# Feed-forward norm of a decoder trunk: its factors made with tokens on partitions and spread by products, with three neighbouring orders changed

## The chip, the cores and the metric

The kernel runs on one core of a Trainium2 chip, as one program in one launch. The metric is the device time of that program in microseconds. Five engines work beside each other, each through its own list of instructions, and meet through semaphores: TensorE (PE; its weight loads are shown apart as PEld), VectorE (DVE), ScalarE (ACT), GpSimd (POOL) and SyncE (SP), which issues DMAs.

## The reference

One inference step of a two-layer decoder for 1024 prompt tokens and 8 x 4 sample tokens (1056 token columns together), model width 1024, all in float32. Layer 0 mixes by sparse attention and a gated recurrence, layer 1 by causal mean pooling. What the change touches is what follows in both layers:

```
def rmsnorm(x, w):
    return x * rsqrt(mean(x * x, axis=-1) + 1e-6) * w

x = x + swiglu(rmsnorm(x, ffn_norm[i]), w_up[i], w_down[i])     # hidden width 2816
gate = sigmoid(rmsnorm(x, ple_norm[i]) @ w_ple_gate[i])
x = x + (p[i] @ w_ple[i]) * gate
```

The mean of the norm runs over the 1024 channels of a token, so the norm has one factor for each token. Outputs are the final rows and the caches.

## The kernel before, in words

The residual stream lies transposed in SBUF as `k.xT`: 8 depth tiles of 128 channels on the partitions by 1056 tokens on the free axis. The stage before leaves in `k.total` (128 by 1056), for each partition, the sum of the squares over the 8 depth tiles; what is missing is the sum over the 128 partitions.

`ffn_embedding` (L2284) runs once for each layer. Its matmuls keep float32 accuracy by splitting both operands into a high part (rounded to float32r) and a low part (the rest), and `three_pass` (L2099) multiplies high by high, high by low and low by high. ACT makes high parts (`high`, `b_highs`, `t_high_of`), DVE the low parts (`low`, `b_lows`, `t_low`).

**The norm (before).** PE multiplies an all-ones 128 x 128 matrix by `k.total` in three groups of 352 tokens (`sum_squares`, L2504), which leaves each token's sum on every partition. ACT takes the square root of the three groups into `gate[:, 0, :]` (`root`, L2663), DVE inverts the 1056 columns (`invert`, L2843). `make_exact(d)` (L2846) then multiplies a depth tile of `k.xT` by the channel weights and by these factors, in two halves of 528 tokens. `b_highs(d)` and `b_lows(d)` split the halves.

**The first unit of the feed-forward part.** `plain(0)` and `plain(4)` (L2507) are products of the first gate block and the first up block with the normed tokens. Each has two depth halves `kh` of 96 matmuls of 264 tokens (4 depth tiles x 2 column tiles x 2 token halves x 2 chunks x 3 passes). `plain(0)` waits for each depth tile through `b_ready`, and for each `kh` for its split weights through `ready`; four blocks of weights have three slots (`slot`, L2360), so `plain_high(3)` waits for the first block to be used. `plain(4)` writes the same eight PSUM bank halves, so it waits until SiLU has read them (`silued`, three parts). While `plain(0)` runs, DVE also makes the sums of operands that the later units need (L2970 to L2976), each 2112 columns wide, and after these the low part of weight block 5 (`plain_low(5)`, L2978), for which `plain(4)` waits as well.

**The later units** use seven products instead of eight: `body` (L2537 on PE), in a loop. Weight sums for them are made by `sums` (L2862): two subtractions or additions of 512 columns each on DVE. Before the loop PE waits for `made`, counted up by L2993 and L2994, which multiply the two halves of the first unit out of the PSUM banks. On DVE `sums(raws[0])` stands ahead of these two.

The order on each engine is written out by hand; nothing reorders it. An engine's instruction that waits holds all that stand behind it.

Of the kernel before, what the change touches and what calls it, by code (L numbers as in the profile page):

```python
# [13 lines left out]
P = 128  # L14
D = 1024
SEQ = 1024
BD, TD = 8, 4
NS = BD * TD
# [2265 lines left out]
def ffn_embedding(k, ctx, block, layer):  # L2284
# [28 lines left out]

    ws = k.sb(ctx, "w_split", [P, 6 * BLOCK], F32R)
    raws = [flat[:, 0:W_COLS], k.sb(ctx, "w_raw", [P, W_COLS])[:]]

# [8 lines left out]
    with ExitStack() as norm:  # L2325
# [10 lines left out]
    (e_made, b_high, b_ready, t_made, t_high, t_ready, ssq, rooted) = k.sems(  # L2336
        ctx, "e_made", "b_high", "b_ready", "t_made", "t_high", "t_ready", "ssq", "rooted")
    (ple_high_made, ple_ready, h_high, h_ready, squared, summed) = k.sems(
        ctx, "ple_w_high", "ple_w_ready", "h_high", "h_ready", "squared", "summed")
# [162 lines left out]
    def _(pe):  # L2502
# [4 lines left out]
        def plain(first):  # L2507

            for kh in range(2):
                pe.wait_ge(ready, first + 2 * kh + 2)  # L2510
                for d in range(4):
                    if first == 0:
                        pe.wait_ge(b_ready, 2 * (4 * kh + d + 1))
                    for i in range(2):
                        for t in range(2):
                            for c in range(2):
                                m = three_pass(pe, ps[:, 2 * PLAIN_SET[i, t] + c, 0:CHUNK], slot_tiles(first + 2 * kh + i, d),
                                               operand_rows(B[kh, t], d), c, (kh, d) == (0, 0), (kh, d) == (1, 3), CHUNK)
                        if d == 3:
                            m.then_inc(used, 1)  # L2520
# [71 lines left out]

        for g in range(2):
            sum_squares(g)
        pe.wait_ge(rooted, 1)
        sum_squares(2)
        pe.wait_ge(rooted, G)
        plain(0)
        pe.wait_ge(silued, 3)
        plain(4)  # L2600
# [38 lines left out]
        ple_gate(0, 0, range(DEPTHS, KD)).then_inc(ple_gate_done, 1)  # L2639
        pe.wait_ge(rooted, G + 1)  # L2640
        sum_squares(2)
# [15 lines left out]
    def _(act):  # L2657
# [19 lines left out]
        def body(t, e, last=False):  # L2677
# [55 lines left out]
            prepare(19)  # L2733

        plain_high(0, 0, 0)
        plain_high(1, 1, 0)
        plain_high(2, 0, 1)
        for g in range(G):
            root(g, g + 1, gate[:, 0, :])
        for d in range(6):  # L2740
            b_highs(d)
# [7 lines left out]
        act.wait_ge(t_made, 1)  # L2749
        t_high_of(T1, unsplit(T1, 1))  # L2750
        act.wait_ge(used, 3)
        plain_high(5, 1, 0)
# [53 lines left out]
        for g in range(G):  # L2806
            root(g, G + g + 1, rstd)

# [23 lines left out]
    def _(dve):  # L2832
# [12 lines left out]

        def make_exact(d):  # L2846
            for t in range(2):
                cols = slice(t * HALF, (t + 1) * HALF)
                dve.scalar_tensor_tensor(exact(d, t), k.xT[:, d, cols], weight[0][:, d:d + 1], gate[:, 0, cols],
                                         ALU.mult, ALU.mult).then_inc(e_made, 1)  # L2850
# [107 lines left out]

        for n, (i, kh) in enumerate(((0, 0), (1, 0), (0, 1))):
            plain_low(n, i, kh)  # L2960
        invert(0, gate[:, 0, :])
        make_exact(0)
        for d in range(1, KD):
            make_exact(d)
# [18 lines left out]
        t_low(2, T3, unsplit(T3, 1))  # L2983
        t_low(3, T4, E[1, 0])
        dve.wait_ge(high_made, 9)
        low(8, product_source(raws[0], 0), True)
        dve.wait_ge(high_made, 10)
        low(9, product_source(raws[0], 1), True)
        dve.wait_ge(landed[0], 16)
        sums(raws[0])  # L2990
        dve.wait_ge(used, 8)
# [63 lines left out]
        split_p(NT)  # L3055
        invert(G, rstd)

# [324 lines left out]
```

## Time and profile before

| what | value |
|---|---|
| median of three timed runs | 3121.63 us (3120.18 to 3129.04) |
| profiled execution, its own time | 3125.15 us |
| its span, first to last instruction | 3123.4 us |
| mean granted TensorE clock | 0.956 |
| busy PE, DVE, ACT | 2860.1, 1968.8, 980.5 us |

The 1.75 us between the profiled time and the span lie around the program. Times in the rows further down are in microseconds from the start of the span. The feed-forward stage of layer 0 begins at 1226.0 and that of layer 1 at 2208.9. In a timeline row the first number is the start, the second the time to the end of the last of the merged instructions, xN their count, and the brackets tell how long the engine was idle before and what ended that. A granted clock of 1.00 is 2.4 GHz and 0.50 is 1.2 GHz.

### The profile page before, as it was taken

The page shows a single profiled execution, that of the slowest core. Times are in us where ns is not written, and L with a number is a line of the kernel's source. Part 1 is how long each engine was busy: PE and PEld are TensorE (multiplying, and loading weights), DVE is VectorE, ACT ScalarE, POOL GpSimd, SP SyncE. Part 2 cuts the span into 40 slices and gives each one's busy share as a digit, 9 for nine tenths or more (in the row PEclk, how much of TensorE's full clock was granted, in tenths as well). Part 3 has the DMA queues.
Part 4 walks back from the last instruction along what each step waited for, and adds up shares of the span by engine and source line. Part 5 has one row for each costly group of instructions (what it writes and reads, how often), then busy time and mean ns, then how long its engine had stood idle before and what let it go on. Part 6 is the DMA issues. An engine that isn't in the chain of part 4 may idle for free. (4 is left out here: it accounts for less than half of the span.)

```text
span 3123.4 us, 46600 instructions
## 1 busy us (share of the span) xinstructions
PE 2860.1 (92%) x18492; PEld 2431.4 (78%) x18492; DVE 1968.8 (63%) x2687; ACT 980.5 (31%) x1644; POOL 476.5 (15%) x486
## 2 busy tenths in 40 slices
PE   6999999899689878999999999894799999999898
PEld 5853444465477567999999999793699999999898
DVE  4699969975577544655555555648855555555653
ACT  3213431242366322322232222421322322223322
POOL 3242345656442130000000000000000000000000
PEclk9999999999899888999999999896899999999999
DMA  6401110466411131111111111111011111111111
GB/s 202 153 25 55 58 47 15 144 203 190 143 45 36 55 117 34 41 55 42 55 42 55 55 41 54 36 34 41 27 44 53 55 43 54 45 52 55 48 39 71
DMA packets 157733, 207.53 MB, mean 66 GB/s; under 512 B 14582, under 2 KB 118686, under 8 KB 157517
## 3 DMA queue, kind: packets, MB, share of 16 engines
q1 hardware_dynamic: 142549, 154.17, 15.5%
q0 software_dynamic: 14976, 50.35, 5.3%
q8 instruction: 159, 2.61, 0.3%
q14 instruction: 49, 0.40, 0.0%
HBM read 182.00 MB, written 22.71 MB: 66 GB/s over the span
## 5 line engine op out<-in xcount | busy, mean ns | idle before, releaser
L2103 PE MATMUL ps<-operands,w_split 128*128 128x264 f32 x7488 | 924.4, 286 | 41.2 <-DVE operands L2856 19.1
L2103 PEld LDWEIGHTS ps<-operands,w_split 128*128 128x128 f32 x7488 | 920.3, 190 | 46.0 <-issue 38.9
L2103 PE MATMUL ps<-hidden,w_split 128*128 128x352 f32 x3168 | 534.6, 330 | 6.9 <-DVE hidden L2879 6.9
L2103 PEld LDWEIGHTS ps<-hidden,w_split 128*128 128x128 f32 x3168 | 526.6, 191 | 7.3 <-DVE hidden L2879 7.3
L2876 DVE TENSOR_TENSOR xT<-xT,ps 128x1056 f32<-128x1056 f32 x176 | 220.7, 1254 | 178.9 <-PE ps L2103 173.7
L374 PE MATMUL ps<-w_chunk,hT 128*128 128x512 f32 (+1 forms) x720 | 318.4, 596 | 0.0
L374 PEld LDWEIGHTS ps<-w_chunk,hT 128*128 128x128 f32 (+1 forms) x720 | 127.0, 181 | 171.1 <-issue 166.7
L2834 DVE TENSOR_TENSOR w_split<-hT,w_split 128x512 fp32r<-128x512 f32 x176 | 121.1, 690 | 169.6 <-ACT w_split L2659 166.5
L2834 DVE TENSOR_TENSOR w_split<-w_raw,w_split 128x512 fp32r<-128x512 f32 x168 | 116.1, 691 | 153.6 <-ACT w_split L2659 150.2
L2659 ACT CAST w_split<-hT 128x512 fp32r<-128x512 f32 x176 | 108.8, 620 | 322.2 <-PE ps L2103 317.8
L2659 ACT CAST w_split<-w_raw 128x512 fp32r<-128x512 f32 x168 | 104.3, 621 | 316.1 <-PE ps L2103 316.1
L2897 DVE TENSOR_TENSOR hT<-ps,hT 128x528 f32<-128x528 f32 x120 | 84.9, 708 | 112.6 <-PE ps L2103 112.6
L2690 ACT COPY hT<-ps 128x528 f32<-128x528 f32 x120 | 72.1, 601 | 249.0 <-PE ps L2103 244.3
L2040 PE MATMUL ps<-hT,w_gate_tile 128*128 128x352 f32 x384 | 128.6, 464 | 0.0
L402 ACT ACTIVATE raw<-ps 128x512 f32<-128x512 f32 (+2 forms) x61 | 33.4, 548 | 285.0 <-PE ps L374 285.0
L2103 PE MATMUL ps<-h_split,ple_w_split 128*128 128x352 f32 x576 | 98.2, 332 | 2.9 <-DVE ple_w_split L3007 2.9
L2103 PEld LDWEIGHTS ps<-h_split,ple_w_split 128*128 128x128 f32 x576 | 95.8, 195 | 4.0 <-DVE ple_w_split L3007 3.5
L2103 PE MATMUL ps<-mix_split,w_out_split 128*128 128x352 f32 x576 | 98.9, 330 | 0.0
L580 DVE TENSOR_SCALAR_CACHE_REDUCE score_hits<-xT,threshold 128x384 uint8<-128x384 f32 (+2 forms) x108 | 95.0, 941 | 1.9 <-issue 0.4
L2103 PEld LDWEIGHTS ps<-mix_split,w_out_split 128*128 128x128 f32 x576 | 94.2, 193 | 0.1
L2040 PEld LDWEIGHTS ps<-hT,w_gate_tile 128*128 128x128 f32 x384 | 66.6, 190 | 35.2 <-issue 11.7
L2103 PE MATMUL ps<-h_split,w_split 128*128 128x352 f32 x576 | 93.8, 322 | 0.0
(404 smaller groups left out, 4010.6 us busy)
## 6 DMA issues: line engine op xcount, KB each, us to landing
hT<-in_w_up SPq DMA_DIRECT2D x22, 1024.0 KB, 6.0
w_raw<-in_w_up SPq DMA_DIRECT2D x22, 1024.0 KB
hT<-in_w_down SPq DMA_DIRECT2D x12, 1024.0 KB
w_chunk<-in_w_in SPq DMA_DIRECT2D x5, 2048.0 KB, 8.8
w_raw<-in_w_down SPq DMA_DIRECT2D x10, 1024.0 KB
hT<-in_w_ple_gate SPq DMA_DIRECT2D x16, 512.0 KB, 3.9
xT<-in_x_prompt SPq DMA_DIRECT2D x8, 512.0 KB, 4.8
w_gate_tile<-in_w_in SPq DMA_DIRECT2D x8, 512.0 KB, 4.9
```

Of the source, the lines that this page charges most:

```text
L374: m = pe.matmul(ps[0:n, j % 4, 0:width[c]], hT[:, d, r * P:r * P + n], weights(i)[:, d, 0:width[c]], start=d == 0, stop=d == KD - 1)
L402: act.activation(dst, src, ACT.Silu if c == "bg" else ACT.Copy).then_inc(taken, 1)
L580: dve.tensor_scalar(self.hit(i), mask_of(self.k, i), self.cand[:, n:n + 1].bitcast(F32), None, op, ALU.add, accum_out=self.count[:, n:n + 1])
L2040: m = pe.matmul(ps[:, 4 * (i % 2) + n, 0:GC], w[:, i % 2, d, :], hT[:, d, n * GC:(n + 1) * GC], start=d == 0, stop=d == KD - 1)
L2103: m = pe.matmul(out, w[a], x[b][:, g * n:(g + 1) * n], start=first and i == 0, stop=last and i == 2, skip_group_check=chained)
L2659: act.copy(tiled(slot(n, 0), like_up), src).then_inc(high_made, 1)
L2690: act.copy(half(to[0], to[1]), bank_set(2 if j == 3 else OWN[u])).then_inc(kept, 1)
L2834: dve.tensor_tensor(tiled(slot(n, 1), like_up), src, tiled(slot(n, 0), like_up).bitcast(F32), ALU.subtract).then_inc(ready, 1)
L2876: dve.tensor_tensor(x, x, bank_cols(ps, bank), ALU.add).then_inc(drained, 1)
L2897: dve.tensor_tensor(to, bank_set(q), to, ALU.add).then_inc(combined, 1)
```

## The change

On PE, nine matmuls of one column each replace the three wide ones. Each takes 128 tokens of `k.total` as the stationary operand and a single column of ones, so that the sums of 128 tokens land on 128 partitions, as column `r` of bank 6. ACT takes one square root of 128 by 9 numbers, DVE one reciprocal. DVE then multiplies the identity by each column, which gives diagonal matrices side by side in `spread` (three instructions of 640, 384 and 32 columns), and PE multiplies the all-ones matrix by these in four chunks of 264 columns: every partition then holds all 1056 factors, in banks 0 to 3. ACT copies them in two halves into `gate[:, 0, :]`, and `make_exact(0)` waits for each half by itself.

Further: `b_lows(0)` and `plain_low(2)` come ahead of `make_exact(1)` on DVE, and `b_highs(0)` ahead of `plain_high(2)` on ACT. One-element activations ask for the square-root table at the start and for the SiLU table after `t_high_of(T1)`. `plain(4)` starts when the first SiLU part is through and waits for all three only ahead of its second column tile. `sums(raws[0])` moves ahead of `low(8)` and `low(9)` on DVE. The second norm of the stage (`rstd`) keeps its form; only its counts of `ssq` and `rooted` change.

```diff
--- before.py
+++ after.py
@@ -2312,6 +2312,8 @@
     hidden = [k.hidden[:, 1], k.hidden[:, 0]]
 
     ws = k.sb(ctx, "w_split", [P, 6 * BLOCK], F32R)
+    factor = k.sb(ctx, "norm_factor", [P, NT + 2])
+    spread = gate[:, 1, :]
     raws = [flat[:, 0:W_COLS], k.sb(ctx, "w_raw", [P, W_COLS])[:]]
 
     with ExitStack() as embedding:
@@ -2335,6 +2337,7 @@
         "down_done", "drained")
     (e_made, b_high, b_ready, t_made, t_high, t_ready, ssq, rooted) = k.sems(
         ctx, "e_made", "b_high", "b_ready", "t_made", "t_high", "t_ready", "ssq", "rooted")
+    factor_turned, factor_spread, factor_copied = k.sems(ctx, "factor_turned", "factor_spread", "factor_copied")
     (ple_high_made, ple_ready, h_high, h_ready, squared, summed) = k.sems(
         ctx, "ple_w_high", "ple_w_ready", "h_high", "h_ready", "squared", "summed")
     (p_turned, p_high, p_low, ple_gate_done, ple_taken, gated, ple_done, termed, x_made) = k.sems(
@@ -2512,6 +2515,8 @@
                     if first == 0:
                         pe.wait_ge(b_ready, 2 * (4 * kh + d + 1))
                     for i in range(2):
+                        if (first, kh, d, i) == (4, 0, 0, 1):
+                            pe.wait_ge(silued, 3)
                         for t in range(2):
                             for c in range(2):
                                 m = three_pass(pe, ps[:, 2 * PLAIN_SET[i, t] + c, 0:CHUNK], slot_tiles(first + 2 * kh + i, d),
@@ -2590,13 +2595,18 @@
                                    [p_split[:, i, a, :] for a in range(2)], g, i == 0, i == KP - 1)
             m.then_inc(ple_done, 1)
 
-        for g in range(2):
-            sum_squares(g)
-        pe.wait_ge(rooted, 1)
-        sum_squares(2)
-        pe.wait_ge(rooted, G)
+        for r in range(NT + 1):
+            at = min(r * P, R - P)
+            m = pe.matmul(ps[:, 6, r:r + 1], k.total[:, at:at + P], k.ones[:, 0:1], start=True, stop=True)
+        m.then_inc(ssq, 1)
+        for c in range(4):
+            pe.wait_ge(factor_turned, 1 if c < 2 else 3)
+            m = pe.matmul(ps[:, c, 0:CHUNK], k.ones[:], spread[:, c * CHUNK:(c + 1) * CHUNK], start=True, stop=True)
+            if c % 2:
+                m.then_inc(factor_spread, 1)
+        pe.wait_ge(factor_copied, 2)
         plain(0)
-        pe.wait_ge(silued, 3)
+        pe.wait_ge(silued, 1)
         plain(4)
         pe.wait_ge(t_ready, 4)
         pe.wait_ge(made, 2)
@@ -2637,7 +2647,7 @@
         for g in range(2):
             sum_squares(g)
         ple_gate(0, 0, range(DEPTHS, KD)).then_inc(ple_gate_done, 1)
-        pe.wait_ge(rooted, G + 1)
+        pe.wait_ge(rooted, 2)
         sum_squares(2)
         ple_gate(1, 3, range(DEPTHS, KD)).then_inc(ple_gate_done, 1)
         for n in range(2):
@@ -2732,12 +2742,17 @@
             prepare(18)
             prepare(19)
 
+        act.activation(factor[:, NT + 1:NT + 2], k.eps[:, 0:1], ACT.Sqrt)
+        act.wait_ge(ssq, 1)
+        act.activation(factor[:, 0:NT + 1], ps[:, 6, 0:NT + 1], ACT.Sqrt, bias=k.eps[:, 0:1], scale=1.0 / D).then_inc(rooted, 1)
         plain_high(0, 0, 0)
         plain_high(1, 1, 0)
+        for t in range(2):
+            act.wait_ge(factor_spread, t + 1)
+            act.copy(half(gate[:, 0, :], t), ps[:, 2 * t:2 * t + 2, 0:CHUNK]).then_inc(factor_copied, 1)
+        b_highs(0)
         plain_high(2, 0, 1)
-        for g in range(G):
-            root(g, g + 1, gate[:, 0, :])
-        for d in range(6):
+        for d in range(1, 6):
             b_highs(d)
         act.wait_ge(used, 1)
         plain_high(3, 1, 1)
@@ -2748,6 +2763,7 @@
         plain_high(4, 0, 0)
         act.wait_ge(t_made, 1)
         t_high_of(T1, unsplit(T1, 1))
+        act.activation(factor[:, NT + 1:NT + 2], k.eps[:, 0:1], ACT.Silu)
         act.wait_ge(used, 3)
         plain_high(5, 1, 0)
         act.activation(gate[:, 0, :].rearrange("p (c n) -> p c n", c=4), ps[:, 0:4, 0:CHUNK], ACT.Silu).then_inc(silued, 1)
@@ -2804,7 +2820,7 @@
         act.wait_ge(p_turned, NT + 1)
         act.copy(p_part(NT, 0), p_bank(NT)).then_inc(p_high, 1)
         for g in range(G):
-            root(g, G + g + 1, rstd)
+            root(g, g + 2, rstd)
 
         def sigmoid(n):
             act.wait_ge(ple_taken, n + 1)
@@ -2843,8 +2859,8 @@
                 dve.reciprocal(x[:, g * GC:(g + 1) * GC], x[:, g * GC:(g + 1) * GC])
             dve.drain()
 
-        def make_exact(d):
-            for t in range(2):
+        def make_exact(d, *halves):
+            for t in halves or range(2):
                 cols = slice(t * HALF, (t + 1) * HALF)
                 dve.scalar_tensor_tensor(exact(d, t), k.xT[:, d, cols], weight[0][:, d:d + 1], gate[:, 0, cols],
                                          ALU.mult, ALU.mult).then_inc(e_made, 1)
@@ -2956,11 +2972,23 @@
             dve.tensor_tensor(up[:, 0, :], up[:, 0, :], gate[:, 0, :], ALU.mult).then_inc(made, 1)
             dve.drain()
 
-        for n, (i, kh) in enumerate(((0, 0), (1, 0), (0, 1))):
+        dve.wait_ge(rooted, 1)
+        dve.reciprocal(factor[:, 0:NT + 1], factor[:, 0:NT + 1])
+        dve.drain()
+        for first, tiles in ((0, 5), (5, 3)):
+            dve.tensor_tensor(spread[:, first * P:(first + tiles) * P].rearrange("p (r n) -> p r n", n=P),
+                              k.ident[:][:, None, :].broadcast_to([P, tiles, P]),
+                              factor[:, first:first + tiles, None].broadcast_to([P, tiles, P]), ALU.mult).then_inc(factor_turned, 1)
+        dve.tensor_scalar(spread[:, SEQ:R], k.ident[:, P - NS:P], factor[:, NT:NT + 1], None, ALU.mult).then_inc(factor_turned, 1)
+        for n, (i, kh) in enumerate(((0, 0), (1, 0))):
             plain_low(n, i, kh)
-        invert(0, gate[:, 0, :])
-        make_exact(0)
-        for d in range(1, KD):
+        for t in range(2):
+            dve.wait_ge(factor_copied, t + 1)
+            make_exact(0, t)
+        b_lows(0)
+        plain_low(2, 0, 1)
+        make_exact(1)
+        for d in range(2, KD):
             make_exact(d)
             b_lows(d - 1)
             if d == 6:
@@ -2982,12 +3010,12 @@
         plain_low(7, 1, 1)
         t_low(2, T3, unsplit(T3, 1))
         t_low(3, T4, E[1, 0])
+        dve.wait_ge(landed[0], 16)
+        sums(raws[0])
         dve.wait_ge(high_made, 9)
         low(8, product_source(raws[0], 0), True)
         dve.wait_ge(high_made, 10)
         low(9, product_source(raws[0], 1), True)
-        dve.wait_ge(landed[0], 16)
-        sums(raws[0])
         dve.wait_ge(used, 8)
         dve.wait_ge(silued, 3)
         dve.tensor_tensor(half(up[:, 1, :], 1), bank_set(2), half(gate[:, 1, :], 1), ALU.mult).then_inc(made, 1)
@@ -3053,7 +3081,7 @@
         stat(KD - 1)
         split_p(NT - 1)
         split_p(NT)
-        invert(G, rstd)
+        invert(1, rstd)
 
         def take_ple(n):
             dve.wait_ge(ple_gate_done, n + 1)
```

## Rows read from the trace of the kernel before

**Rows 1.** Page, first part: busy time, share of the span, instructions of each engine.
```profile
PE 2860.1 (92%) x18492; PEld 2431.4 (78%) x18492; DVE 1968.8 (63%) x2687; ACT 980.5 (31%) x1644; POOL 476.5 (15%) x486
```

**Rows 2.** Waits of PE: who waited for whom: total us, times, longest.
```profile
PE ps L2103 <- DVE operands L2856: 19.1, 2, 9.6
...
PE ps L2103 <- issue: 8.8, 6, 1.8
```

**Rows 3.** Timeline of layer 0, from the stage's start to PE's start.
```profile
1226.03 2.69 PE L2504 MATMUL ps<-square_total,ones 128*128 128x352 f32 x4 [4.61 <-PEq L125]
...
1229.56 6.78 DVE L2843 RECIPROCAL hT<-hT 128x352 f32<-128x352 f32 x3 [1.01 <-ACT hT L2663]
...
1236.42 2.80 DVE L2849 SCALAR_TENSOR_TENSOR exact<-xT,vec,hT 128x528 f32<-128x528 f32 x4
...
1240.38 1.44 DVE L2849 SCALAR_TENSOR_TENSOR exact<-xT,vec,hT 128x528 f32<-128x528 f32 x2
...
1240.61 9.59 PE L2103 MATMUL ps<-operands,w_split 128*128 128x264 f32 x63 [9.48 <-DVE operands L2856]
```

**Rows 4.** Timeline of layer 0, where the first product ends and the second starts.
```profile
1253.44 0.69 DVE L2834 TENSOR_TENSOR w_split<-hT,w_split 128x512 fp32r<-128x512 f32 x1
...
1265.36 1.28 ACT L2753 ACT_TABLE_LOAD   x1
...
1268.29 0.69 DVE L2834 TENSOR_TENSOR w_split<-w_raw,w_split 128x512 fp32r<-128x512 f32 x1
...
1269.13 26.51 PE L2103 MATMUL ps<-operands,w_split 128*128 128x264 f32 x192 [2.99 <-DVE w_split L2834]
```

**Rows 5.** Timeline of layer 0, between the second product and the loop.
```profile
1294.87 0.69 DVE L2834 TENSOR_TENSOR w_split<-hT,w_split 128x512 fp32r<-128x512 f32 x1 [6.07 <-ACT w_split L2659]
1295.48 0.68 DVE L2864 TENSOR_TENSOR hT<-hT 128x512 f32<-128x512 f32 x1
1296.24 0.69 DVE L2866 TENSOR_TENSOR square_total<-hT 128x512 f32<-128x512 f32 x1
...
1299.32 10.89 PE L2103 MATMUL ps<-operands,w_split 128*128 128x264 f32 x76 [3.67 <-DVE hT L2994]
```

**Rows 6.** Timeline of layer 1, the same stretch as in rows 3.
```profile
2208.90 3.86 PE L2504 MATMUL ps<-square_total,ones 128*128 128x352 f32 x6 [4.73 <-PEq L125]
...
2222.15 1.44 DVE L2849 SCALAR_TENSOR_TENSOR exact<-xT,vec,hT 128x528 f32<-128x528 f32 x2
...
2222.38 26.09 PE L2103 MATMUL ps<-operands,w_split 128*128 128x264 f32 x192 [9.62 <-DVE operands L2856]
...
2235.80 0.69 DVE L2834 TENSOR_TENSOR w_split<-hT,w_split 128x512 fp32r<-128x512 f32 x1 [0.59 <-ACT w_split L2659]
```

**Rows 7.** Windows: length, busy PE PEld DVE ACT POOL, granted clock, DMA share, GB/s.
```profile
1226.00:1232.00 6.00, 4.23 (x6) 1.68 (x6) 4.33 (x5) 4.49 (x7) 0.00 (x0) 0.50 0.55 175
1299.30:1305.00 5.70, 5.68 (x35) 5.69 (x36) 1.96 (x3) 1.03 (x2) 0.00 (x0) 0.72 0.00 0
2280.50:2286.00 5.50, 5.50 (x27) 5.50 (x28) 1.90 (x3) 0.06 (x1) 0.00 (x0) 0.54 0.01 3
2400.00:2700.00 300.00, 295.32 (x2223) 294.71 (x2222) 165.83 (x208) 86.67 (x143) 0.00 (x0) 1.00 0.15 50
```

**Rows 8.** Timeline of PE: narrow float32 products with a 128 x 128 stationary.
```profile
577.66 0.63 PE L1761 MATMUL ps<-fold,row 128*128 128x32 f32 x4
```

**Rows 9.** Windows: granted clock during those.
```profile
577.50:578.50 1.00, 0.95 (x10) 0.78 (x8) 1.00 (x3) 0.27 (x1) 0.00 (x0) 1.00 0.28 66
```

**Rows 10.** Lines L1761 and L2504 by themselves: ns min/median/max.
```profile
L1761 PE MATMUL ps<-fold,row x4: 276/276/297, 577.7 to 578.0; 128*128 128x32 f32 x4
...
L2504 PEld LDWEIGHTS ps<-square_total,ones x24: 188/240/338, 1226.0 to 2997.9; 128*128 128x128 f32 x24
```

**Rows 11.** Groups of ACT by shape: busy us, mean ns, idle before.
```profile
L3275 ACT ACTIVATE y_stat<-y_stat,eps 128x1 f32<-128x1 f32 x8 | 2.4, 294 | 0.5
...
L2690 ACT COPY hT<-ps 128x528 f32<-128x528 f32 x120 | 72.1, 601 | 249.0 <-PE ps L2103 244.3 <-DVE hT L2884 4.7
```

## The prediction

> **What bounds the kernel now.** The page's first part says that PE sets the time: it is busy for 92% of the span [rows 1]. So a change is worth what it takes from PE's idle stretches, and I read the waits of PE next. The wait at the head of the feed-forward stage stands there with 19.1 us for the two layers [rows 2]; the loops further on wait for little and run at the full clock [rows 2, 7]. I then read the timelines from the stage's start, asking at each of PE's pauses which engine ended it. The reader is to see three pauses in each layer. In the first, PE makes the sums, then waits 9.48 us until the first depth tile is split [rows 3]. In the second, 2.99 us, both the SiLU and a weight block are waited for, and DVE's weight block comes last [rows 4]. In the third, 3.67 us, PE waits for DVE's products out of the banks, and two additions stand ahead of these [rows 5]. Between the first and second pause DVE has no idle time in layer 0: the rows of DVE from 1236.42 to 1268.98 follow each other, and the weight block of L2834 at 1253.44 has no bracket [rows 3, 4]. So the second product starts when DVE has done its list, and what counts for the first part of the change is when DVE's list gets going, not when PE does.
>
> **The norm, part by part.** Zero is PE's first sum (1226.03 and 2208.90) [rows 3, 6]. Before, DVE reaches depth tile 2, from where its list is the same in both kernels, at 1240.38 - 1226.03 = 14.35 us in layer 0 and at 2222.15 - 2208.90 = 13.25 us in layer 1. After:
>
> The nine narrow products are not in the trace. Each is two records on PE, as each wide one is (four records for the first two) [rows 3]. The nearest row has four records of 32 columns with a 128 x 128 stationary in 0.63 us, the last taking 0.28 by itself: (0.63 - 0.28) / 3 = 0.117 us each, at a granted clock of 1.00 [rows 8 to 10]. Here the clock is 0.50 [rows 7], so I double it: 18 x 0.233 = 4.2 us, and 0.3 for the last to come out: 4.5 us. The low end is that the clock does not matter, 18 x 0.117 = 2.1 us, so 2.1 less; the high end is one load after another at the 338 ns that a load of the sums takes at most, 18 x 0.104 = 1.9 us more [rows 10]. I take the doubled one, since the wide sums, too, are products of float32 at this clock.
>
> The Trainium skill bears on this place (TensorE: Matmul & The Clock Gate, the section on LDWEIGHTS): a weight load takes its columns over 1.2 in ns, 107 ns for 128, with no word on the clock. The row at the full clock agrees within a tenth (117 ns); no row here shows the load alone at half clock. By that figure the nine would take an estimated 18 x 0.107 = 1.9 us, and the time would come out near that of the cheap rival below, about 3115.5.
>
> Then the square root of 9 columns, 0.29 us [rows 11], to 4.8; the reciprocal, priced like it, to 5.1; the first diagonal product on DVE, 640 columns by the 0.69 us of 512 [rows 4], 0.86, to 6.0. The first two spread products are four records of 264 columns: 2.69 us for four of 352 [rows 3] by 0.75 makes 2.0, to 8.0. ACT's copy of 528 columns takes 0.60 [rows 11], to 8.7 with the handovers. The second pair ends 1.8 later, at 9.8, its copy at 10.4. DVE's first half of depth tile 0 (2.80 / 4 = 0.70) [rows 3] is done by then, and its second half at 11.2. The high part follows on ACT (0.60) to 11.85, the low part on DVE (0.69) to 12.55, and PE starts at about 12.7 (before: 14.58 and 13.48) [rows 3, 6]. DVE goes on with weight block 2, to 13.2, which it had done at the very start before, and depth tile 1 (two halves), to 14.6. So depth tile 2 starts at 14.6 us: 0.25 later in layer 0 and 1.35 later in layer 1. Three reciprocals of together 6.78 us are gone [rows 3], but nine loads, a diagonal, a spread and a copy have taken their place, and the two halves make DVE wait where it ran through before.
>
> What hides the rest: PE's earlier start is given back at weight block 3, which stands in DVE's list behind depth tile 6 and its predecessor's low part; PE waits some 2 us there instead. In layer 1 DVE had 0.59 us of idle time at this place, waiting for PE through ACT [rows 6]; PE is now ahead, so that goes, and 1.35 - 0.6 = 0.75 us is left. The early square-root table costs nothing, since ACT has 4.5 us to wait for the sums; without that cover it would cost a load, 1.28 [rows 4]. The early SiLU table, and the wait for one SiLU part instead of three, gain nothing: the weight block at 1268.29 ends the second pause, and stays where DVE's list puts it. If DVE came earlier, they would be worth up to a load. The ends for this part are thus those of the narrow products. The broadcast operands of the diagonal could run at any rate between none and twice the cost (0.9 us more for each layer); I take the ordinary one, as they are float32 of the same kind.
>
> **The moved sums.** DVE now adds where it was idle for 6.07 us [rows 5]; the data have landed, since the weights of the next block are split from the same tile. Two additions, from 1295.48 to 1296.93, leave the third pause. The end of PE's product, 1299.32 - 3.67 = 1295.65, now releases DVE, 0.1 after the low part at 1294.87 is done. The multiplications start near 1295.75 instead of behind 1296.93 and a drain, which I put at 1297.1: 1.35 us in each layer, 2.7 in all, and the pause falls to 2.3 us. What is late next is the product out of the banks itself. A loss here would need the tile's data late; the low part of block 8, which the additions now precede, is used only behind the third pause.
>
> **The sum.** +0.25 + 0.75 - 2.7 = -1.7 us. Against the profiled execution's own 3125.15 us that is 3123.4; against the median of the three runs shown, 3.5 us lower, 3121.63 - 1.7 = 3119.9 us.
>
> **Rivals.** (1) The clock holds over the shorter third pause. After it PE ran at 0.72 for 5.7 us in layer 0 and at 0.54 for 5.5 in layer 1 [rows 7], which is 1.6 + 2.5 = 4.1 us of full-clock work. Pauses of up to 1.8 us in the loops left the clock at 1.00 [rows 2, 7], those of 2.99 and more did not; 2.3 lies between. Time: 3121.63 - 5.8 = 3115.8. For it speaks the 1.8, against it that 2.3 is still most of the pause before.
>
> (2) Cheap narrow products: at 0.117 us each the lists start 2.1 us earlier, -1.85 in layer 0 and -0.75 - 0.59 = -1.35 in layer 1 (DVE waits for nothing there any more). With the sums -5.9: 3115.7. For it speaks that loading, not the columns, is what these do; against it that the clock is half.
>
> (3) Dear narrow products, the one that ends slower: loads of 0.338 us in a row hold back all that follows, 3.7 us for both layers, and the result is +2.0: 3123.6. It turns slower than before from 0.233 + 1.7 / 36 = 0.28 us each. For it speaks that loads of these very sums took up to that long; against it, that a load can start while the one before is under way.
>
> (4) The first part does what it says and PE's earlier start counts in full: 1.9 + 0.8 + 2.7 = 5.4 us, 3116.2. Against it stands that DVE has no idle time to give.
>
> **How the numbers follow.** Forecast 0.45, rival 1 0.2, rival 2 0.15, both 0.05 (-10.0 us: 3111.6), rival 3 0.08, rival 4 0.03, something not priced here 0.04. The range reaches from the two together, 3112, to rival 3 with 2.4 us for a dearer diagonal or a clock spell that starts at a worse moment, 3126. What a measurement of this kernel can tell from no change is about 0.3%, 9.4 us. Only rivals 1 and 2 together pass it, and a part of the single ones with the scatter of the medians: faster 0.11. Slower by as much, 0.05, is left for what has no price. Within: 0.84.
>
> **What would show it.** In the changed profile: 18 narrow records over some 4.2 us; DVE at depth tile 2 some 14.6 us after the first of them in both layers; PE's first split product near 12.7, and a new pause of about 2 us ahead of its second depth half, ended by DVE's L2834; the second pause still ended by DVE, at the same distance; the third near 2.3 us. The prediction is wrong if DVE reaches depth tile 2 before 13 us or after 16, if the second pause moves with PE's start, or if the third stays above 3 us.

## The result, and the profile after

The changed kernel took 3137.28 us (median of six runs, 3133.42 to 3145.05), the kernel before 3122.32 beside it: a ratio of 1.0043, 95% interval 1.0032 to 1.0054, so some 13 us slower by the ratio (15.0 between the two medians). I had forecast 3119.9 within 3112 to 3126. The profiled execution's own time is 3137.01 us, its span 3135.2, 11.8 longer than before.

The first part of the page after shows PE with 12.3 us more work and 40 more records than in [rows 1]:

```profile
PE 2872.4 (92%) x18532; PEld 2445.4 (78%) x18532; DVE 1958.8 (62%) x2689; ACT 981.1 (31%) x1648; POOL 476.4 (15%) x486
```

The waits of PE in the changed kernel (who waited for whom: total us, times, longest). The wait of [rows 2] at the stage's head has gone from 19.1 to 6.0 us plus 3.0 for the diagonals, and the line of L3022 is the third pause; but "issue" has gone from 8.8 us in six pauses to 18.5 in nine:

```profile
PE ps L2103 <- issue: 18.5, 9, 2.8
...
PE ps L2103 <- DVE w_split L2850: 8.0, 4, 3.0
PE ps L2103 <- DVE operands L2872: 6.0, 2, 3.0
...
PE ps L2103 <- DVE hT L3022: 4.5, 2, 2.3
...
PE ps L2604 <- DVE hT L2979: 3.0, 2, 1.5
```

The new records in both layers take 2 x (3.97 + 3.88) = 15.7 us (timeline below) in place of 4.23 in layer 0 and 3.86 in layer 1 [rows 6, 7]. That is 7.6 of the 12.3: nearly 5 us of PE's further work belong to lines that were not changed, and 9.7 us of its new idle time to "issue". So I read the timelines first at the place that was changed, then at those nine. Layer 0 after, from the stage's start (answers to [rows 3]):

```profile
1228.35 1.28 ACT L2745 ACT_TABLE_LOAD   x1 [2.16 <-PEq L125]
1228.36 3.91 PEld L2600 LDWEIGHTS ps<-ones,square_total 128*128 128x128 f32 x18 [4.87 <-issue]
1228.39 3.97 PE L2600 MATMUL ps<-ones,square_total 128*128 128x1 f32 x18 [4.61 <-PEq L125]
...
1232.70 0.21 DVE L2976 RECIPROCAL norm_factor<-norm_factor 128x9 f32<-128x9 f32 x1 [5.22 <-ACT norm_factor L2747]
1232.99 1.29 DVE L2979 TENSOR_TENSOR hT<-ident,norm_factor 128x640 f32<-128x640 f32 x2
...
1233.87 3.88 PE L2604 MATMUL ps<-hT,ones 128*128 128x264 f32 x8 [1.52 <-DVE hT L2979]
...
1240.75 7.43 PE L2103 MATMUL ps<-operands,w_split 128*128 128x264 f32 x37 [2.99 <-DVE operands L2872]
1241.12 2.80 DVE L2865 SCALAR_TENSOR_TENSOR exact<-xT,vec,hT 128x528 f32<-128x528 f32 x4
```

PE's rows of the same layer up to the loop (answers to [rows 4, 5]): the new pause is 0.86 us, the second is 3.00 as before, the third 2.26.

```profile
1256.20 11.94 PE L2103 MATMUL ps<-operands,w_split 128*128 128x264 f32 x96 [0.86 <-DVE w_split L2850]
1271.14 25.10 PE L2103 MATMUL ps<-operands,w_split 128*128 128x264 f32 x192 [3.00 <-DVE w_split L2850]
1298.49 1.74 PE L2103 MATMUL ps<-operands,w_split 128*128 128x264 f32 x12 [2.26 <-DVE hT L3022]
```

And of layer 1 (answers to [rows 6]):

```profile
2208.46 3.97 PE L2600 MATMUL ps<-ones,square_total 128*128 128x1 f32 x18 [4.73 <-PEq L125]
...
2220.82 14.38 PE L2103 MATMUL ps<-operands,w_split 128*128 128x264 f32 x96 [2.99 <-DVE operands L2872]
...
2251.21 26.45 PE L2103 MATMUL ps<-operands,w_split 128*128 128x264 f32 x192 [3.02 <-DVE w_split L2850]
2279.92 20.28 PE L2103 MATMUL ps<-operands,w_split 128*128 128x264 f32 x153 [2.26 <-DVE hT L3022]
```

Measured from the stage's first product to the end of the third pause, layer 0 goes from 73.29 us (1299.32 - 1226.03) to 70.10, layer 1 from 71.57 (2280.47 - 2208.90) to 71.46: 3.3 us are gained there. The loops behind them, taken from the end of that pause to PE's first wait for hidden tiles (the loop's four rounds and the products written out behind it), go from 647.59 to 649.68 us and from 649.02 to 661.99. The other stretches (up to layer 0's stage, between the layers, behind layer 1's loop) give +2.4, -1.7 and -0.6. Sum (layer 0's stage, its loop, layer 1's stage, its loop, the other stretches): -3.2 + 2.1 - 0.1 + 13.0 + 0.1 = 11.9, the 11.8 of the span but for rounding. **The loss is in layer 1's loop, in which no line was changed.**

That loop runs four times, so PE jumps back three times. PE's rows after, at the first jump:

```profile
2408.83 1.12 PE L2103 MATMUL ps<-operands,w_split 128*128 128x264 f32 x8
2411.53 0.51 PE L2103 MATMUL ps<-operands,w_split 128*128 128x264 f32 x2 [1.58 <-issue]
2414.34 1.92 PE L2103 MATMUL ps<-operands,w_split 128*128 128x264 f32 x8 [2.30 <-issue]
```

and in the kernel before:

```profile
2407.77 3.43 PE L2103 MATMUL ps<-operands,w_split 128*128 128x264 f32 x27
2412.49 3.77 PE L2103 MATMUL ps<-operands,w_split 128*128 128x264 f32 x29 [1.29 <-issue]
```

Before, a jump costs one pause. After, PE runs two matmuls and stops again. The other two jumps look the same (1.78 + 2.83 and 1.68 + 2.57 us); the pauses at the three sum to 12.74 us where they were 4.67. The remaining 4.9 us of the 13.0 are the clock (windows after: length, busy PE PEld DVE ACT POOL, granted clock, DMA share, GB/s):

```profile
2414.34:2416.34 2.00, 2.00 (x10) 2.00 (x10) 0.00 (x0) 0.00 (x0) 0.00 (x0) 0.50 0.04 8
2416.34:2418.34 2.00, 2.00 (x14) 2.00 (x14) 0.00 (x0) 0.00 (x0) 0.00 (x0) 0.71 0.00 0
2418.34:2420.34 2.00, 2.00 (x18) 2.00 (x18) 0.58 (x1) 1.12 (x2) 0.00 (x0) 1.00 0.00 0
```

From 2414.34 PE is at 0.50, the 1.2 GHz level, then comes back to 1.00: 1.0 + 0.6 us lost. The 168 matmuls behind the three jumps take 22.1, 23.0 and 22.1 us without the pauses, where they took 20.6 each before: 5.5 us lost. Of these 0.7 come back behind the third pause, where the first 168 take 22.1 us in place of 22.8. In the kernel before the clock stayed at 1.00 behind the jump:

```profile
2412.40:2418.40 6.00, 5.91 (x48) 5.91 (x49) 2.87 (x5) 1.12 (x2) 0.00 (x0) 1.00 0.02 5
```

What PE waits for there, no engine's row shows. What moves in that time is one packet (DMA in the changed kernel from 2409 to 2414: queue, packets, MB, share of 16 engines):

```profile
q8 instruction: 1, 0.02, 1.2%
```

It begins at 2412.1, in the second pause, and the one before it at 2408.8, just ahead of the first pause. In the kernel before, too, a packet begins 0.6 us after the restart, at 2413.1, but there PE runs meanwhile.

The page's line for that queue over the whole span gives 162 packets and 2.65 MB, 16 KB each; an instruction in PE's built list is 64 bytes, so a packet is a piece of 256 instructions. The change makes PE's list longer by 40 instructions in each layer (26,291 to 26,371 in all). Counted in the list as built, the first instruction of layer 1's loop lay at position 169 of its piece of 256 and lies at 249 now, **7 instructions ahead of the next piece**. Layer 0's went from 39 to 79. The loop opens with two instructions that are neither loads nor matmuls, and behind these a load and a matmul take turns, so its first 7 instructions hold three loads and two matmuls. That is what ran between the two pauses: two matmuls in the row above, and three loads in PEld's:

```profile
2411.53 0.42 PEld L2103 LDWEIGHTS ps<-operands,w_split 128*128 128x128 f32 x3 [1.79 <-issue]
```

The Trainium skill (Runtime: NRT & Kernel Launch, Instruction fetch mechanics) describes the mechanism: blocks of 16 KiB fetched ahead in sequence, and a taken branch out of what is loaded waits for its target's block. The packets of 16 KB agree.

### The profile page after: what moved, and what is told of

Read it like the earlier page. It is cut to its first block and busy times, and to the rows that moved or that the text cites. A ratio compares the mean times of both kernels' runs of the same rounds, so it can differ in the third digit from the quotient of the medians.

```text
span 3135.2 us, 46686 instructions
## 1 busy us (share of the span) xinstructions
PE 2872.4 (92%) x18532; PEld 2445.4 (78%) x18532; DVE 1958.8 (62%) x2689; ACT 981.1 (31%) x1648; POOL 476.4 (15%) x486
## 3 DMA queue, kind: packets, MB, share of 16 engines
q8 instruction: 162, 2.65, 0.4%
## 5 line engine op out<-in xcount | busy, mean ns | idle before, releaser
L2103 PE MATMUL ps<-operands,w_split 128*128 128x264 f32 x7488 | 930.9, 287 | 37.0 <-issue 18.5
```

The costliest lines, as they stand in the source:

```text
L2103: m = pe.matmul(out, w[a], x[b][:, g * n:(g + 1) * n], start=first and i == 0, stop=last and i == 2, skip_group_check=chained)
```

## The experiments

Theory F (fetch): the jump back loads only the piece it lands in; PE runs to that piece's end and waits for the next one, so what decides is the loop's place in the list. The rivals: the added work or the new order costs the loop time; the added instructions cost by their number.

**1. The changed kernel, loop moved across the piece's end.** Waits that are already fulfilled make list length and nothing else; two of them make one instruction of PE's list.

```
         m.then_inc(turned, 1)
+        for _ in range(16):
+            pe.wait_ge(buf_landed, 16)
         pe.wait_ge(gathered, 1)
```

> The changed kernel with 16 waits on a long reached semaphore put into PE's list in the pooling stage, where PE idles for 15 us; they make 8 instructions, so that the loop of layer 1 starts behind a multiple of 256 instructions instead of 7 ahead of it. Nothing else differs. Theory F (where the loop's first instructions lie in PE's list decides; code is fetched in pieces of 16 KB): the second pause of some 2.3 to 2.8 us behind each of the 3 back jumps of layer 1 goes, and the slow clock behind it; that loop takes 649 to 651 us instead of 662.0, the kernel about 3125 us, 11 to 13 under the changed kernel and within 0.2% of the kernel before. Rival W (the changed order of the work on DVE and ACT, or the shorter third pause, puts the loop into a worse rhythm): 662 us and about 3137 us as before.

Measured: 3120.39 us beside 3123.11, ratio 0.9992 (0.9982 to 1.0001). Eight more instructions bring the time down by half a per cent. Layer 1's loop takes 647.89 us, and its jumps have one pause of 1.28 to 1.44 us:

```profile
2402.83 2.34 PE L2103 MATMUL ps<-operands,w_split 128*128 128x264 f32 x18
2406.61 5.61 PE L2103 MATMUL ps<-operands,w_split 128*128 128x264 f32 x44 [1.44 <-issue]
```

**2. The kernel before, with the list 80 instructions longer.** No work of the change is in it; its layer 1 loop lies at 249.

```
         m.then_inc(turned, 1)
+        for _ in range(160):
+            pe.wait_ge(buf_landed, 16)
         pe.wait_ge(gathered, 1)
```

> The kernel before with 160 such waits at the same place, 80 instructions, as many as the change adds to PE's list ahead of the loop of layer 1; no work is changed. Theory F: the loop of layer 1 starts 7 instructions ahead of a multiple of 256, gets the second pause behind each back jump and takes 660 to 663 us instead of 649.0; the kernel about 3122 + 12 = 3134 us. Rival W: 649 us, 3122 to 3124 us.

Measured: 3136.07 us, ratio 1.0042 (1.0026 to 1.0059), the changed kernel's 1.0043 without the change. The loop takes 662.13 us, and PE stops behind two matmuls again:

```profile
2414.40 0.51 PE L2103 MATMUL ps<-operands,w_split 128*128 128x264 f32 x2 [1.42 <-issue]
2417.19 8.01 PE L2103 MATMUL ps<-operands,w_split 128*128 128x264 f32 x53 [2.29 <-issue]
```

With the first run this settles where the 13 us come from: the work is not needed for the loss, and the loss is not needed for the work.

**3. The moved sums alone**, in the kernel before:

```
+        dve.wait_ge(landed[0], 16)
+        sums(raws[0])
         dve.wait_ge(high_made, 9)
         low(8, product_source(raws[0], 0), True)
         dve.wait_ge(high_made, 10)
         low(9, product_source(raws[0], 1), True)
-        dve.wait_ge(landed[0], 16)
-        sums(raws[0])
```

> The kernel before with one edit of the change: the two additions on DVE ahead of the loop are moved before the low parts of blocks 8 and 9. PE's list is as long as before. Theory F: the third pause falls from 3.67 to 2.3 us in each layer, the loops take as long as before (647.6 and 649.0 us), the kernel 2.7 us less, or up to 4 more if the clock holds: 3116 to 3120 us. Rival W: the shorter third pause lengthens the loops, above 3122 us.

Measured: 3119.01 us, ratio 0.9987 (0.9975 to 0.9998). The third pause is 2.26 us in both layers; the loops start 1.37 and 1.17 us earlier. The edit's own rows on PE and DVE:

```profile
1298.05 12.20 PE L2103 MATMUL ps<-operands,w_split 128*128 128x264 f32 x86 [2.26 <-DVE hT L2994]
```

```profile
1295.02 0.69 DVE L2834 TENSOR_TENSOR w_split<-hT,w_split 128x512 fp32r<-128x512 f32 x1 [4.51 <-ACT w_split L2659]
1295.83 0.71 DVE L2993 TENSOR_TENSOR hT<-ps,hT 128x528 f32<-128x528 f32 x1
```

The additions have left the place between the low part and the product out of the banks, as foreseen from [rows 5].

**4. The norm's part without the moved sums**, with the padding of experiment 1 (sums put back as in the kernel before).

> The changed kernel with the two additions back at their old place and with the 8 padding instructions of the first run of this call. Theory F: the loop of layer 1 as in that run (649 to 651 us), the third pause back at 3.67 us: 2.7 us above that run, about 3127.5 us. If the norm itself is a loss, as the prediction had it (+1.0 us for both layers), this is slower than before by about 1 us and by what the loop of layer 0 loses (2 us): 3125 to 3126 us. Rival W: near 3139 us.

Measured: 3125.54 us, ratio 1.0007 (0.9997 to 1.0017): no change that can be told. Its loops start at +71.56 and +71.54 us where before they started at +73.29 and +71.57. Of the 1.73 us in layer 0, 1.38 are the clock in the second product (25.13 us in place of 26.51).

**5. Both loops moved away from any edge**: 120 fulfilled waits ahead of layer 0's projection and 200 at the place of experiment 1.

```
+        for _ in range(120):
+            pe.wait_ge(x_landed[0], 16)
         for n in range(KD):
...
+        for _ in range(200):
+            pe.wait_ge(buf_landed, 16)
         pe.wait_ge(gathered, 1)
```

> The changed kernel with padding waits ahead of both loops (120 waits, 60 instructions, in the projection stage; 200 waits, 100 instructions, in the pooling stage), so that neither loop's start nor its end lies within 20 instructions of a multiple of 256 (starts at 139 and 153 behind one, ends at 83 and 97). In the changed kernel the loop of layer 0 ended 23 behind one and its pauses at the back jump were 1.9 us instead of 1.4. Theory F (the place in PE's list): both loops near 648 us, L0's pauses 1.3 to 1.6 us; some 2 us under the run with 8 padding instructions: 3118 us, and 0.1 to 0.2% under the kernel before. Rival (the pauses of 1.9 us in layer 0 come from the changed order): layer 0 stays at 649.7 us, 3120 us.

Measured: 3119.33 us beside 3125.27, ratio 0.9979 (0.9970 to 0.9989). Layer 0's loop is at 648.28 us with pauses of 1.41 to 1.61 where the changed kernel has 1.88 to 1.97 and 649.68: its 2.1 us, too, were mostly a matter of place, though not by a second pause.

**6. Layer 0's loop put near an edge** (340 and 120 waits at the same two places).

> The same kernel with other padding: 170 instructions in the projection stage put the loop of layer 0 at 7 instructions ahead of a multiple of 256, where the change had put that of layer 1; 60 more put the loop of layer 1 at 33 ahead. Theory F: layer 0 now has the two pauses at each back jump and takes 660 to 663 us; layer 1, with some 16 matmuls (about 2 us) to run before the next piece is needed, keeps a second pause of 0.5 to 1.3 us and takes 650 to 654 us; the kernel 3134 to 3139 us. Rival (something of layer 1 makes its loop slow): layer 0 stays at 648 to 650 us, 3120 to 3123 us.

Measured: 3131.84 us, ratio 1.0023 (1.0013 to 1.0033). This missed for layer 0: no second pause there, loop 646.75 us. Layer 1's loop, 33 instructions ahead of the next piece, did as expected: PE runs 15 matmuls and then stops for 0.81 us.

```profile
2413.32 2.10 PE L2103 MATMUL ps<-operands,w_split 128*128 128x264 f32 x15 [1.32 <-issue]
2416.23 13.95 PE L2103 MATMUL ps<-operands,w_split 128*128 128x264 f32 x114 [0.81 <-issue]
```

The median is above what the loops explain. The 170 instructions stand on PE's path ahead of layer 0, whose stage starts at 1233.74 us here, and the profiled execution, at 3126.27 us, is the fastest of the nine; what the others lost is not seen.

**7. The early table loads and the one-part wait for the SiLU undone**, on the kernel of experiment 1.

```
-        act.activation(factor[:, NT + 1:NT + 2], k.eps[:, 0:1], ACT.Sqrt)
...
-        act.activation(factor[:, NT + 1:NT + 2], k.eps[:, 0:1], ACT.Silu)
...
-                        if (first, kh, d, i) == (4, 0, 0, 1):
-                            pe.wait_ge(silued, 3)
...
-        pe.wait_ge(silued, 1)
+        pe.wait_ge(silued, 3)
```

> The run with 8 padding instructions, with the early table loads and the wait for one SiLU part undone (both tables load where they are first needed, the second product waits for all three parts). The prediction costed these at nothing: the second pause is ended by DVE's weight block. Expected 3120.4 us as in that run, PE's first product in layer 0 at 12.4 us, the second pause 3.0 to 3.3 us. Rival (the early tables are worth a load): layer 0 starts later by up to 1.28 us if the load is not covered by the nine sums, and the second pause grows by up to 1.3 us in both layers: 3122 to 3124 us.

Measured: 3121.31 us, ratio 0.9989 (0.9980 to 0.9999). PE's first split product stays at +12.36 us, the second pause at 3.02: these edits are worth nothing, as worked out.

**8. The old order of the first two depth tiles**, on the kernel of experiment 1: the split of depth tile 0 back behind the making of tile 1, and weight block 2 back ahead of the norm, on DVE and ACT. DVE's part:

```
-        for n, (i, kh) in enumerate(((0, 0), (1, 0))):
+        for n, (i, kh) in enumerate(((0, 0), (1, 0), (0, 1))):
...
         make_exact(0, t)
-        b_lows(0)
-        plain_low(2, 0, 1)
-        make_exact(1)
-        for d in range(2, KD):
+        for d in range(1, KD):
```

> The run with 8 padding instructions, with the split of depth tile 0 back behind the making of tile 1 and weight block 2 back ahead of the norm, as in the kernel before. The prediction had it that PE's start does not matter, since DVE's list ends the second pause: PE starts some 1.5 to 2 us later (14 instead of 12.4), the pause ahead of the second depth half (0.8 to 1.0 us) goes, and with 0.7 us less on DVE behind the factors the second pause ends as early or up to 1 us earlier: 3119 to 3120.5 us. Rival (an early start of PE counts in full): 3.5 us more for both layers, 3124 us.

Measured: 3118.85 us, ratio 0.9983 (0.9973 to 0.9993). PE starts 1.2 and 0.8 us later (+13.55, +13.12), there is no pause ahead of the second depth half, and the second pause starts and ends 0.2 and 0.9 us earlier than in experiment 1 (0.4 of the 0.9 are layer 1's narrow products, which took 3.54 us in place of 3.97). So by the timeline PE's early start is not only given back, the order that makes it costs a little; the two medians (0.9983 and 0.9992) can't be told apart.

**9. Layer 0's loop put at an edge, second try**: 266 waits ahead of layer 0's projection, built position 212.

> The changed kernel with 266 waits that are already fulfilled (133 instructions of PE's) ahead of project_out's first product. No work changes. Counted in the list as built, layer 0's loop then begins at position 212 of a piece of 256, 44 instructions ahead of the next piece; layer 1's at 126. If the place of the loop's start decides (theory F), and the loaded list lies in layer 0 some 27 to 37 instructions further than the built one, as the pauses of the run with 170 instructions suggested, the loop begins 7 to 17 ahead of a piece: a second pause of 1.5 to 2.8 us follows two to eight matmuls after each of layer 0's three back jumps, that loop takes 653 to 662 us instead of 649.7, layer 1's takes 647 to 649 without a second pause, and the median is 3123 to 3134. If the loaded list lies where the built one does, the second pause is below 0.8 us after some 22 matmuls, and layer 0's loop takes 647 to 651. If the second pause belongs to layer 1 alone (the rival), layer 0 shows none and the median is 3118 to 3122.

Measured: 3131.32 us beside 3127.07, ratio 1.0019 (1.0009 to 1.0029). The second pause is there, at all three jumps, behind 12 matmuls:

```profile
1428.90 1.71 PE L2103 MATMUL ps<-operands,w_split 128*128 128x264 f32 x12 [1.53 <-issue]
1431.84 1.38 PE L2103 MATMUL ps<-operands,w_split 128*128 128x264 f32 x9 [1.23 <-issue]
```

So it isn't layer 1's alone. Its place is neither of the two that I had expected: in the list the loop's two opening instructions with 12 loads and 12 matmuls make 26 instructions to the piece's end, not 44. (In layer 1 the built list fits at each distance: 7 instructions hold two matmuls, 16 seven, 33 fifteen.) The loaded list of layer 0 seems to lie some 18 instructions further than the built one, which would also put experiment 6's loop past the edge (249 + 18 is 267). Why it does, no run shows. The pause was shorter than expected (1.23 to 1.32 us), and the loop, at 651.58 us, a little below its range. Here, too, the profiled execution (3124.64 us) is the fastest of its kernel, and the median lies above what the loop shows.

**10. The order of experiment 8 with the placing of experiment 5**, meant as the best of what was learnt.

> The changed kernel with the old order of the first two depth tiles (weight blocks 0 and 2 ahead of them on DVE and ACT) and with 120 and 200 waits that are already fulfilled (60 and 100 instructions of PE's), so that the loops begin at positions 139 and 153 of a piece. Theory: the two gains add up, those of the placed kernel (3119.3 beside 3125.3) and 0.3 to 0.8 us a layer for the order: loops of 646.5 to 648.5 us in both layers, no second pause, loop starts near +70.0 and +69.5, median 3116 to 3120, 0.997 to 0.999 of the kernel before. If the order's gain is lost in the loop's own scatter, it comes out at the placed kernel's 0.998.

Measured: 3118.75 us beside 3127.07, ratio 0.9978 (0.9968 to 0.9989): faster than the kernel before by 0.2%, faster than the changed one by more, and not to be told from experiment 5's 0.9979.

**11. The kernel before with layer 1's loop 16 instructions ahead of a piece** (142 waits at the place of experiment 2).

> The kernel before with 142 waits that are already fulfilled (71 instructions of PE's) ahead of layer 1's loop, so that this loop begins at position 240 of a piece, 16 instructions ahead of the next one; layer 0 is as before. Theory F (a jump back loads the piece it lands in, PE runs to that piece's end and waits for the next one): the second pause comes after some seven matmuls, and is shorter than behind two by the time of five, 1.5 to 2.1 us; layer 1's loop takes 652 to 660 us, the median is 3126 to 3134. If the pause does not depend on the distance, it is 2.3 to 2.8 us again and the loop 660 to 663. If the extra instructions themselves cost the time (rival), their 71 cost nearly what 80 did, about 12 us, with the pause after two matmuls as before.

Measured: 3138.78 us, ratio 1.0043 (1.0028 to 1.0059). Seven matmuls, then 1.96 us, all as expected; the loop takes 658.03 us. (The median is above its range. In the profiled execution layer 0, which is as before, starts 3.7 us later and its loop takes 2.3 us longer: that is how far single stretches scatter.) Distance decides, not the number of added instructions, for with nine fewer than in experiment 2 PE gets five matmuls further:

```profile
2414.05 1.11 PE L2103 MATMUL ps<-operands,w_split 128*128 128x264 f32 x7 [1.44 <-issue]
2417.11 2.13 PE L2103 MATMUL ps<-operands,w_split 128*128 128x264 f32 x8 [1.96 <-issue]
```

## Why the prediction was wrong

**The step that failed** is "The sum": it went from the three pauses straight to the kernel's time and so took the loops as those of before, while the change gave PE 40 more instructions a layer ahead of them. That term was missing, and measured +13.0 us in layer 1 and +2.1 in layer 0. (In layer 0 the pauses at the jumps are 1.7 us longer and the clock behind the second costs 1.6, while the clock that held behind the third pause gives 1.4 back.) [Rows 2] held the hint: "issue: 8.8, 6, 1.8" is three jumps in each layer, and I read it only as a bound for what the clock bears. The 0.04 for "something not priced here" is where the truth lay; the range, made from the bounds of the priced terms, could not hold it. Where the loop would land was chance: with eight more instructions (experiment 1) the ratio is 0.9992, an estimated 3119.8 us beside 3122.32, and the forecast would have been met with the term still missing.

The priced steps, one by one:

- **Narrow products**: 18 records, 3.97 us, against 4.2, at a granted clock of 0.50 (window below). Doubling the row of the full clock was right; rivals 2 and 3 fall. (Loads at half clock could have been read in [rows 10] after all: L2504's took 188 to 338 ns, and those of layer 0's stage ran at 0.50 [rows 7].) By the figure on LDWEIGHTS in the Trainium skill (TensorE: Matmul & The Clock Gate) the 18 would have taken an estimated 1.9 us; the loads took 3.91 here, 217 ns each, and the measurement decides.
- **Diagonals and spread**: the two diagonals of 640 and 384 columns took 1.29 us together, so broadcast operands cost nothing extra (the first was priced at 0.86 by itself); eight spread records took 3.88, against 3.8 (from 6.0 to 9.8).
- **PE's first split product** at +12.36 us in both layers (12.7), DVE at depth tile 2 at 1241.12 + 1.40 - 1228.39 = 14.1 (14.6). The new pause is there, by DVE's weight block as foreseen, but 0.86 and 1.07 us long, not 2.
- **End of the second pause**: still by DVE, at +42.75 us in both layers, against 43.10 and 42.59 before. The norm's part by itself is thus -0.35 and +0.16, where I had +0.25 and +0.75: 0.6 less in each, of which 0.5 is DVE's earlier start on depth tile 2. Experiment 4 bears it out.
- **Moved sums**: -1.41 us in the third pause of each layer (-1.35); experiment 3 has them by themselves.
- **Clock behind the pauses** (rival 1): half of it. The product between the second and third pauses took 25.10 us in place of 26.51 in layer 0, and 26.45 in place of 25.31 in layer 1, by whether the clock stood near 0.75 or near 0.50 in its first 6 us; that the two nearly cancel is luck. Behind the third pause it held in layer 0 and fell in layer 1:

```profile
1228.30:1240.70 12.40, 7.85 (x26) 6.43 (x26) 5.82 (x11) 5.66 (x10) 0.00 (x0) 0.50 0.25 85
1298.40:1304.10 5.70, 5.61 (x46) 5.62 (x47) 2.69 (x4) 1.12 (x2) 0.00 (x0) 1.00 0.00 0
2279.90:2285.40 5.50, 5.48 (x32) 5.49 (x33) 1.94 (x3) 0.75 (x2) 0.00 (x0) 0.69 0.02 3
```

- **PE's early start counts in full** (rival 4): no, by the new pause and experiment 8.

The stretches of the priced terms come to -3.3 us against -1.7, or -3.0 without the clock in the second product; moved off the edge, the change is worth 0.2% (experiments 5 and 10), which is within what I called no change.

## What to carry to other kernels

An edit that alters how many instructions an engine has ahead of a loop moves the loop in its list. After such an edit read the loop's own time and the engine's "issue" pauses at the jumps back before judging the edit, and if a second pause stands there, move the loop by some fulfilled waits and time both versions again. The gain of a small edit (here 3 us) can be a quarter of what the place takes (13 us).

## What the hardware showed that I had not expected

At each jump back PE stood for 1.3 to 2.5 us in every kernel here, mostly for less than 2.0. Where the loop begins just ahead of a piece, PE restarts a second time 2.8 to 3.3 us after the first restart, whatever it runs in between, so the matmuls in that time are hidden and the rest is the pause. The packets of the instruction queue show the same: at all fifteen such jumps a packet begins 0.5 to 1.2 us after the first restart, and PE goes on 2.2 to 2.6 us after that. The longest, 3.3, is the jump whose packet began 1.2 us after the restart.

| loop's start | matmuls between | second pause, us | restart to restart, us | granted clock in the 6 us behind | loop, us |
|---|---|---|---|---|---|
| changed, layer 1, 7 ahead | 2 | 2.30 | 2.81 | 0.73 | 661.99 |
| experiment 2, layer 1, 7 ahead | 2 | 2.29 | 2.79 | 0.72 | 662.13 |
| experiment 11, layer 1, 16 ahead | 7 | 1.96 | 3.06 | 0.57 | 658.03 |
| experiment 9, layer 0, 26 ahead by its matmuls | 12 | 1.23 | 2.94 | 1.00 | 651.58 |
| experiment 6, layer 1, 33 ahead | 15 | 0.81 | 2.91 | 1.00 | 650.21 |
| experiment 1, layer 1, 1 past | - | none | - | - | 647.89 |

(The pauses are those of the first jump.) The clock makes it dearer. Behind the pairs of pauses it fell at all three jumps of the changed kernel and of experiments 2 and 11, and held at those of experiments 6 and 9. In experiment 11, behind 1.44 and 1.96 us with 1.11 us of work between:

```profile
2417.10:2423.10 6.00, 5.99 (x30) 5.99 (x31) 0.69 (x1) 1.12 (x2) 0.00 (x0) 0.57 0.01 3
```

A pair is not needed, and length alone does not decide. In the kernel before, single pauses of up to 1.8 us left the clock at 1.00 [rows 2, 7]; one of 1.97 us in layer 0 of the changed kernel let it fall (first row), as did one of 1.74 in layer 0 of experiment 11; one of 2.46 in layer 0 of experiment 7 did not (second row):

```profile
1559.38:1565.38 6.00, 6.00 (x36) 6.00 (x37) 2.24 (x4) 1.12 (x2) 0.00 (x0) 0.72 0.01 3
1425.67:1431.67 6.00, 6.00 (x49) 6.00 (x50) 2.22 (x4) 1.12 (x2) 0.00 (x0) 1.00 0.01 3
```

The single pauses are longest, 1.88 to 2.46 us, in layer 0 of the five kernels whose loop lies there at position 79 (the changed one and experiments 1, 4, 7 and 8). At all fifteen of these jumps one more packet begins 4.2 to 4.3 us ahead of the restart, while PE still runs, and the next packet only 0.6 to 1.8 us behind it; by the built list the loop ends 23 instructions into a new piece. At every other jump that packet is missing and the pause is 1.8 us at most. That the one packet holds up the other fits, but no run shows it by itself; experiment 5, which moved the loop, has neither the packet nor the long pauses.

Open are the 18 instructions or so by which layer 0's loaded list seems to lie off the built one, and what lets the clock fall behind one pause and hold behind a longer one.
